# Emptying the values' bank first and splitting x units ten places ahead in a decoder block on eight cores

**Profile.** One profiled execution on the slowest core, in us unless ns is written; L12 is line 12 of the kernel. 1 busy time (PEld: TensorE's weight loads), 2 busy tenths in 40 slices (PEclk: granted clock), 3 DMA queues, 4 the chain that ended last, 5 costly groups with the idle time before them and its releaser, 6 DMA issues.

```text
span 1016.6 us, 11328 instructions; the slowest of 8 cores (1007.4 to 1016.6 us)
## 1 busy us (share of the span) xinstructions
PE 883.8 (87%) x4475; PEld 451.7 (44%) x4475; DVE 243.2 (24%) x417; ACT 206.0 (20%) x335; POOL 28.4 (3%) x29
## 2 busy tenths in 40 slices
PE   8999989999999988787999999987777777776765
PEld 6666866656666655445665334322222221111111
DVE  5756433224455433330011111000000000000001
ACT  4533431131321223333222112010000001000000
POOL 5300000000000000000000000000000000000000
PEclk9999999999999989788999999999999999999999
DMA  8967577989865479437957999999999999999996
GB/s 279 309 182 223 178 219 216 272 264 290 252 255 168 155 229 325 171 125 218 339 201 222 337 322 337 323 336 325 332 331 328 331 316 343 326 339 324 341 324 205
DMA packets 77572, 277.36 MB, mean 273 GB/s; under 512 B 8768, under 2 KB 8816, under 8 KB 77456
## 3 DMA queue, kind: packets, MB, share of 16 engines
q1 hardware_dynamic: 76800, 274.38, 83.1%
q0 software_dynamic: 720, 2.26, 0.9%
HBM read 275.03 MB, written 0.52 MB: 271 GB/s over the span
## 4 chain that ended last, share of the span: by engine, by line
DMA 34%; PE 24%; DVE 2%; ACT 2%; issue 1%; DVEq 0%; SPq 0%; ACTq 0%
DMA w_raw<-in_w 34%; PE ps L503 23%; PE ps L552 1%; ACT probs L1074 0%; DVE w_lo L1351 0%; DVE negmax L1466 0%; ACT w_hi L1014 0%; DVE y L1749 0%; ACT own_out L1041 0%; DVE probs L1476 0%; DVE ob L1635 0%; DVE rsum L1472 0%; ACT L1005 0%; ACT L1250 0%; DVE rsum L1474 0%
## 5 line engine op out<-in xcount | busy, mean ns | idle before, releaser
L503 PE MATMUL ps<-w_raw,h_gained 128*64 128x512 f32 x704 | 183.6, 624 | 48.7 <-DMA w_raw<-in_w 47.3
L503 PE MATMUL ps<-w_raw,hidden 128*64 128x512 f32 x352 | 95.8, 616 | 39.9 <-DMA w_raw<-in_w 38.6
L1351 DVE TENSOR_TENSOR w_lo<-w_raw,w_hi 128x1024 fp32r<-128x1024 f32 x56 | 73.7, 1317 | 200.6 <-ACT w_hi L1014 200.4
L503 PEld LDWEIGHTS ps<-w_raw,h_gained 128*64 128x64 f32 x704 | 40.2, 138 | 173.2 <-DMA w_raw<-in_w 121.5
L503 PE MATMUL ps<-w_raw,own_x 128*64 128x512 f32 x448 | 111.2, 621 | 0.0
L503 PE MATMUL ps<-x_hi,w_hi 128*128 128x512 f32 x256 | 103.7, 410 | 4.0 <-ACT w_hi L1014 2.0
L503 PE MATMUL ps<-x_lo,w_hi 128*128 128x512 f32 x256 | 99.5, 393 | 0.0
L503 PE MATMUL ps<-x_hi,w_lo 128*128 128x512 f32 x256 | 99.5, 393 | 0.0
L1014 ACT ACTIVATE w_hi<-w_raw 128x1024 fp32r<-128x1024 f32 x56 | 59.2, 1058 | 153.1 <-DMA w_raw<-in_w 132.9
L503 PEld LDWEIGHTS ps<-w_raw,hidden 128*64 128x64 f32 x352 | 18.3, 134 | 114.9 <-DMA w_raw<-in_w 95.0
L503 PEld LDWEIGHTS ps<-x_hi,w_hi 128*128 128x128 f32 x256 | 48.4, 189 | 30.3 <-issue 15.9
(11 more groups left out here) (284 smaller groups left out, 872.8 us busy)
## 6 DMA issues: line engine op xcount, KB each, us to landing
w_raw<-in_w SPq DMA_DIRECT2D x504, 512.0 KB, 18.3
x_in<-in_x_t SPq DMA_DIRECT2D x8, 512.0 KB, 13.2
w_raw<-in_x_tok SPq DMA_DIRECT2D x8, 512.0 KB, 13.0
cmp_in_k<-cmp_in_k POOLq DMA_DIRECT2D x2, 256.0 KB, 5.1
cmp_in_v<-cmp_in_v POOLq DMA_DIRECT2D x2, 256.0 KB, 6.9
rope_k<-in_rope_k POOLq DMA_DIRECT2D x1, 512.0 KB, 7.5
x_own<-in_x_own POOLq DMA_DIRECT2D x1, 512.0 KB, 4.5
out<-y SPq DMA_DIRECT2D x4, 128.0 KB, 2.3
```

The costliest lines, as they stand in the source:

```text
L503: return nc.tensor.matmul(o, l, r, start=start, stop=stop, skip_group_check=True)
L1351: tt(low[r][:], raw[r][:], whi[p][:].bitcast(F32), SUB).then_inc(lo_ready, 1)
```

**Old kernel.**

- median of 3 runs: 1018.48 us (1016.64 to 1019.28)
- profiled execution, its own time: 1018.39 us
- its span, slowest core (6): 1016.6 us
- spans of the cores: 1007.4 to 1016.6 us
- mean granted TensorE clock by core: 0.965 to 0.980
- busy share on core 6: PE, DVE, ACT, POOL: 87%, 24%, 20%, 3%
- HBM read: 275.03 MB, 271 GB/s over the span

**Reference program.**

```python
proj = xn @ w_in                       # xn = rms_norm(x); 10800 columns, cut into 14 parts
oa = hgrn2_mixer(qa, fa, ia, ga, lb)   # 8 heads of 128, gated linear recurrence, chunks of 64
ya = (rms(oa) * a_norm_g * silu(ga)) @ w_proj_a
ob = nsa_mixer(qb, kc, vc, ks, vs, kw, vw, nsa_g, ...)   # 16 heads of 64, 4 key/value heads
yb = ob @ w_proj_b
merged = sigmoid(merge_a) * ya + sigmoid(merge_b) * yb
h = x + rms_norm(merged @ w_out)
out = h + rms_norm((silu(rms_norm(h) @ w_gate) * (rms_norm(h) @ w_up)) @ w_down)
```

**Modification.** Three edits. In VectorE's step, the copy of bank 7 comes first, then maxima(k), then weigh(k - 1) in place of weigh(k). In ScalarE's side, take_own moves behind the block of the turns and steps. Units named X are split at max(v - 10, place of split unit n - 2) in place of max(v - 5, ...). For X 0 that is ("mb2", 6), step 8, in place of ("mb3", 3), step 13; for X 1 ("mb3", 3) in place of ("X", 0); from X 2 on the place of X(n - 2) in place of X(n - 1), and for X 7 that of X 5 in place of ("I", 11). The order of the loads and TensorE's program stay as they are.

```diff
+X_AHEAD = 10
...
-    return [n for n, v in enumerate(SPLIT_UNITS) if n >= 2 and u == max(v - SPLIT_AHEAD, SPLIT_UNITS[n - 2])]
+    return [n for n, v in enumerate(SPLIT_UNITS) if n >= 2 and u == max(v - (X_AHEAD if STREAM[v][0] == "X" else SPLIT_AHEAD), SPLIT_UNITS[n - 2])]
...
-                if name in OWN_BLOCKS and q == n_units(name) - 1:
-                    take_own(name)
                 if here == ("F0", 0):
...
                         if k < STEPS:
                             exponentiate(k)
+                if name in OWN_BLOCKS and q == n_units(name) - 1:
+                    take_own(name)
                 if here in SPLIT_AT:
...
                     if k is not None:
-                        if k < STEPS:
-                            maxima(k)
-                            weigh(k)
                         if 0 <= k - VALUE_LAG < STEPS and (k - VALUE_LAG) % 2:
                             hp = (k - VALUE_LAG) // 2
                             dve.wait_ge(v_done_first, 2 * hp + 2)
                             dve.wait_ge(v_done, 2 * hp + 2)
                             dve.tensor_copy(OBF[:, hp, :], ps[:, 7, 0:OWN]).then_inc(o_ready, 1)
+                        if k < STEPS:
+                            maxima(k)
+                        if 0 <= k - 1 < STEPS:
+                            weigh(k - 1)
                 if here in SPLIT_AT:
```

**Estimate beforehand.** Weight transfers bound the last 450 us, whose start TensorE's arrival at I 15 sets. Steps 14.2 plus X units 10.4 make 24.6, less 2.6 of lower clock: 22.0 net off 1018.39, 996.4 us; range 988.5 to 1003.5.

**Effect.** Faster: a run takes 2.4% less time than it did.

| | before | after |
|---|---|---|
| median of the runs, us | 1017.84 (1016.64 to 1019.28, 4 runs) | 993.43 (990.67 to 995.11, 4 runs) |
| ratio after/before, 95% interval | | 0.9757 (0.9726 to 0.9788) |
| profiled execution, us | 1018.39, span 1016.6 | 995.11, span 993.2 |
| spans of its eight cores, us | 1007.4 to 1016.6 | 979.2 to 993.2 |
| mean granted clock of its cores | 0.965 to 0.980 | 0.984 to 0.991 |

The change saves 24.4 us. The time lies 3.0 us under the forecast of 996.4, within its range, in the band of the rival "no relapse and less new waiting". The slowest core is now core 2.

The account below looks back on a forecast made before the run.

Parts of the forecast that it names:

- no relapse and less new waiting: Rival for the steps: 2.6 of lower clock and up to 5.1 us of waits stay away; 988 to 994, chance 0.20.
- the relapse: TensorE behind the waits of steps 9 and 10: one spell of lower clock, costing 2.6 us.
- weighing in odd steps: TensorE's turn waits 0.35 us for the later weighing in each of five odd steps, 1.8 in all.
- X 0's split, step 9: The split in step 8 delays maximum and weighing, so TensorE's next turn comes 1.2 us late.
- X 1's split, step 14: The split in step 13 delays the weighing, so TensorE's next turn comes 0.6 to 0.8 us late.
- own block, step 10: TensorE waits for the own block, taken behind step 9's exponential: 1.3 us new, between 0.8 and 2.0.
- The early splits: Splits of X 0 and X 1 in steps 8 and 13: 2.0 us of new wait, between 0 and 3.5.
- X units: Behind the steps: 9.1 us of waits for low parts go, with 1.3 of lower clock, 10.4 saved.
- Clock stays low: Rival: the steps keep the lower clock although the waits go, costing 4.6 us or more; 999 to 1003, chance 0.17.
- VectorE becomes the bound: Rival: TensorE's turn waits for weighing in ten steps, 4 us in all; 1000.4 us, chance 0.05.
- Transfers take the x gain: Rival: idle transfer time is not free when needed, so 10.4 us are lost; 1006.8 us, chance 0.04.
- ScalarE held by an x unit: Slower rival: X 0's split at step 8 waits for its load, holding the exponential; chance 0.04 with other slower cases.

Follow-up runs that it names:

- x units alone: Kernel before with only the X units split ten places ahead; ratio to before 0.9902, profiled 1005.97 us.
- weigh at once: Changed kernel with VectorE's weighing put back in its own step; ratio to before 0.9726, profiled 990.98 us.
- keys later: Kernel before with copy first, own blocks last, X 2 to X 7 split ten places ahead, k2 and k3 parted in steps 4 and 5; ratio 0.9663.
- own block first: Changed kernel with take_own back ahead of the turns and steps; ratio to before 0.9759, profiled 990.19 us.
- VectorE's part alone: Kernel before with only the copy first and the weighing one step behind; ratio to before 0.9858, profiled 1000.49 us.

**Why the prediction was right, and where it was not.**

**The mechanism held.** Both waits of the earlier trace rows went, the clock came back, and I 15 came 25.8 us sooner (544.1 to 518.3), 0.8 more than the 22 to 25 named. The transfers passed it on: 6.0 of idle left, 4.9 predicted, and 1.00 behind.

**The step that failed is the relapse, 2.6 us.** The prediction expected one spell of the lower clock behind the waits of steps 9 and 10, since they follow closely on each other. They came as predicted, 1.13 and 1.16, with the 0.78 of step 11 behind them, and the clock stayed at 1.00 on all eight cores, in each of the three profiles of the changed kernel. Without this term the forecast would have been 993.8. The spell that the price was read from the earlier trace rows stood behind a pause of 3.20, and behind the 1.80 of the earlier trace rows there was none on this core; what the runs show of shorter pauses stands in the last section.

**Part of the closeness is luck.** Between step 4 and I 15 the slowest cores gained 26.9 where 22.0 net were forecast, 4.9 more; 3.5 of that was lost again because core 2 happened to be slower than core 6 outside this stretch. In the medians of the cores the stretch gained 28.5 and the span 26.0. The repeats of the changed kernel gave ratios of 0.9730 and 0.9713, which of 1017.84 would be 990.4 and 988.6 (an estimate), the second just inside the range.

**The new waits**, each by its own step:

| term | predicted | measured |
|---|---|---|
| weighing in odd steps | 0.35 each | 0.27 (steps 7, 13, 15), 0.17 (step 3) |
| X 0's split, step 9 | 1.2 | 1.13 |
| X 1's split, step 14 | 0.6 to 0.8 | 0.36 |
| own block, step 10 | 1.3 | 1.16 |
| step 11 | 0.35 | 0.78 |
| waits for weighing and block together | 5.1 | 4.5 |

The 0.78 at step 11 was counted as an ordinary odd step. But behind the block (412.69) ScalarE rounds att twice (413.26, 413.95) and VectorE twice behind it (414.70, 415.46), so the maximum comes at 416.24 and the weighing too late. The early splits, priced at 2.0, cost 0.9 where the weighing is at once; the waits of 1.13 and 0.36 stand where both edits are made.

**The sums.** Values of step 6 to step 16: 32.4 with nothing in the way, 5.1 of new waits, so 37.5 without a relapse; measured 36.93. Steps 16 and 17: 1.6 less (448.60 to 463.0, then 435.11 to 447.9) against 1.0. Step 4 to step 6 lost 2.6 (12.91 to 10.31), the 1.80 wait and an idle of 0.81 that the trace of before gives to no engine. X units: 10.7 on the slowest core against 10.4, 11.6 in the median of cores. The stretch's 26.9 is so 24.6 and 2.3 of such small change; the slower outside of core 2, 3.5, brought the profiled execution back to 995.11.

**The rivals.** *Clock stays low*: it was 1.00. *VectorE becomes the bound*: it does not. One maximum starts at 382.70, lasts 0.69, and the reciprocal behind it starts at 383.31:

```profile
382.70 0.69 DVE L1467 TENSOR_REDUCE negmax<-ps 128x1 f32<-128x512 f32 x1 [3.73 <-PE ps L504]
383.31 0.15 DVE L1473 RECIPROCAL rsum<-expsum 128x1 f32<-128x1 f32 x1
383.42 0.69 ACT L1075 ACTIVATE probs<-ps,negmax 128x512 f32<-128x512 f32 x1 [1.70 <-DVE negmax L1467]
383.53 0.16 DVE L1475 TENSOR_TENSOR rsum<-rsum,gates 128x1 f32<-128x1 f32 x1
```

The reciprocal starts 0.08 before the maximum ends. By the flush of about the duration less 266 ns in the Trainium skill ("VectorE: DVE Perf Modes", section "The DRAIN you can't avoid") it would stand some 0.4 behind that end. The same section adds "A next op that is not held starts earlier", which the prediction left out; the trace agrees with that sentence, here as in the earlier trace rows. The weighing was waited for in seven places, none in an even step but the one behind X 1's split. *Transfers take the x gain*: refuted by the kernel with the x units alone. *ScalarE held by an x unit*: X 0 is split at 405.82 with no wait for its load.

**The switches of ScalarE's table** cost what the earlier trace rows say: the first load starts at 458.44 and X 3's split, then the next in line, at 463.17, 4.73 later against 4.72 before. The Trainium skill ("ScalarE: Activation LUTs", section "What ACT_TABLE_LOAD costs") counts about 2.66 us for every switch, a load of 1.28 and 1.38 behind it. By it two would take some 2.8 more than the loads alone (an estimate) and use up the cover of 2.5. The trace has the 1.28 but not the rest, and no wait for a column block or a low part appears there.

```profile
458.44 1.28 ACT L1251 ACT_TABLE_LOAD   x1
...
461.76 1.28 ACT L1006 ACT_TABLE_LOAD   x1
463.17 1.04 ACT L1015 ACTIVATE w_hi<-w_raw 128x1024 fp32r<-128x1024 f32 x1
```

**What to carry to other kernels.**

Put the operation that frees a bank for TensorE ahead of work that waits for a later result: the copy, 0.22 long, was worth two thirds of what the stretch gained (19.3 of 28.5). Test each edit of a change alone: here the copy and the splits of X 2 to X 7 gain, and the later weighing and the early splits of X 0 and X 1 cost 2.4 us of the stretch between them (130.3 against 127.9). Count a pause of TensorE of 1.6 us or more twice: once as time, and once, as a chance, as clock for what comes behind it.

**What the runs showed of the hardware that was not expected.**

- **Which pauses lower the clock.** In these kernels TensorE's pauses in the steps were never followed by the lower level at 1.13, 1.16 and 0.78 in a row (24 cores in three profiles) or at 1.4 (8 cores). Behind a pause of 1.64 at step 10 it came on four cores of eight (weigh at once), and again on four of eight (keys later); behind 1.9 on three of eight (own block first) and two of eight (VectorE's part alone); behind 1.81 and 2.19 on seven of eight for at least one of the two. Behind the 2.0 of step 1, the same in 13 profiles, it came on 74 cores of 104. The idle of step 5 fits in: behind 1.81, 1.98 and 2.28 the level fell, behind 1.56 it did not. The same pause in the same kernel is followed by it on one core and not on the next. What decides that on a single core stays open.
- **A pause may buy clock.** Weighing one step behind costs 1.9 in the steps (60.0 against 58.1 on cores at a clock of 1.00) but holds the pause at step 10 at 1.16 in place of 1.64, and the clock at 1.00. So the edit looked neutral in time.
- **Spread between cores from one pause.** The 2.0 us pause of step 1 stood in every kernel but the last. With it the stretch from the values to step 4 takes 15.2 to 19.0 us, by how long the lower level lasts on the core; with a pause of 0.69 it takes 14.0 or 14.1 on all eight cores.
